# A two-layer trunk whose feature vectors come in one packed tile, with the second x block loaded behind four weight pieces

### Which function is being tuned?

```python
for layer in range(2):            # x (8, 4096, 1024) float32; a core has x[c]
    h = rms_norm(x, mix_norm[layer])
    if layer == 0:                # RG-LRU
        u = h @ w_in                                       # 1024 -> 2048
        gate, xb = gelu(u[..., :1024]), u[..., 1024:]
        xc = causal_conv4(xb, conv_w) + conv_b             # per feature
        r = sigmoid(blockdiag16(xc, w_r) + b_r)            # 16 blocks, 64x64
        i = sigmoid(blockdiag16(xc, w_i) + b_i)
        log_a = 8 * r * log_sigmoid(lam)
        hs = scan(a=exp(log_a), b=sqrt(-expm1(2 * log_a)) * i * xc)   # over time
        x = x + (gate * hs) @ w_out
    else:                         # forgetting attention, 16 heads of 64
        q, k, v, f = split(h @ fox_w_in)
        q, k = rms_norm(q, q_gain), rms_norm(k, k_gain)
        c = cumsum(log_sigmoid(f + b_f))
        x = x + softmax(causal(q @ k.T / 8 + c_t - c_s)) @ v @ fox_w_out
    x = x + relu(rms_norm(x, mlp_norm[layer]) @ w1)**2 @ w2   # 1024 -> 4096 -> 1024
```

### What was edited?

The host packs the ten feature vectors of the recurrent phase into one [128, 80] input, already in the layout of the tile; one DMA loads it. The attention projection gets a [128, 10] input in the same way, the last phase a [128, 8] one. The gate weights come from the host as [128, 1024] with the zeros between their 64x64 blocks, so that the two memsets and the wait for them are gone and two DMAs stand in place of four. In the recurrent phase the second x block is issued after the fourth weight piece; in `fox_project` the first x block is issued ahead of the weights and the second at the end of the loads.

```diff
-def columns(vec):
-    return vec.rearrange("(c p) -> p c", p=128)
...
+        pt = sc.sb("pt", list(par.shape), F32)
+
+        def vec(i):
+            return pt[:, 8 * i:8 * i + 8]
+
+        g2c = vec(0)
...
-        npar = 1
         if lru:
-            npar = 10
...
+            g1c = vec(1)
...
+            cw = pt[:, 16:48].rearrange("p (k c) -> p k c", k=4)
+            cb, brh, bih, clh = vec(6), vec(7), vec(8), vec(9)
...
             @block.sync
             def _(sp):
-                for b in range(2):
-                    sp.dma_start(out=xt[b][:], in_=feature_rows(src, b * T, T)).then_inc(x_in[b], 16)
-                sp.dma_start(out=g2c[:], in_=columns(g2), allow_slow_non_contiguous=True).then_inc(par_in, 16)
-                if lru:
-                    sp.dma_start(out=g1c[:], in_=columns(g1), allow_slow_non_contiguous=True).then_inc(par_in, 16)
-                    for k in range(4):
-                        sp.dma_start(out=cw[:, k, :], in_=columns(conv_w[k, :]),
-                                     allow_slow_non_contiguous=True).then_inc(par_in, 16)
-                    for t, v in ((cb, conv_b), (brh, b_r), (bih, b_i), (clh, lam)):
-                        sp.dma_start(out=t[:], in_=columns(v), allow_slow_non_contiguous=True).then_inc(par_in, 16)
+                sp.dma_start(out=xt[0][:], in_=feature_rows(src, 0, T)).then_inc(x_in[0], 16)
+                sp.dma_start(out=pt[:], in_=par).then_inc(par_in, 16)
+                if not lru:
+                    sp.dma_start(out=xt[1][:], in_=feature_rows(src, T, T)).then_inc(x_in[1], 16)
                 seen = set()
                 for i, (b, kind, k) in enumerate(pieces):
...
                     sp.dma_start(out=ring[i % RING][:], in_=scratch[kind][k][0]).then_inc(ring_in[i % RING], 16)
+                    if lru and i == 3:
+                        sp.dma_start(out=xt[1][:], in_=feature_rows(src, T, T)).then_inc(x_in[1], 16)
...
             @block.vector
...
-                    dve.memset(wrb[:], 0.0).then_inc(wzero, 1)
-                    dve.memset(wib[:], 0.0).then_inc(wzero, 1)
...
-                    dve.wait_ge(par_in, 16 * npar)
+                    dve.wait_ge(par_in, 16)
...
             @block.gpsimd
...
-                    pool.wait_ge(wzero, 2)
-                    for wt, ws in ((wrb, w_r), (wib, w_i)):
-                        v = ws.rearrange("(c two) d e -> two d c e", two=2)
-                        pool.dma_start(out=wt[0:64, :, 0:64], in_=v[0]).then_inc(wgate_in, 16)
-                        pool.dma_start(out=wt[64:128, :, 64:128], in_=v[1]).then_inc(wgate_in, 16)
+                    pool.dma_start(out=wrb[:], in_=w_r).then_inc(wgate_in, 16)
+                    pool.dma_start(out=wib[:], in_=w_i).then_inc(wgate_in, 16)
...
...
+        pt = sc.sb("pt", [128, 10], F32)
+        gcol, gq, gk = pt[:, 0:8], pt[:, 8:9], pt[:, 9:10]
...
             @block.sync
             def _(sp):
+                sp.dma_start(out=xt[0][:], in_=feature_rows(src, 0, T)).then_inc(x_loaded[0], 16)
+                sp.dma_start(out=pt[:], in_=par).then_inc(par_in, 16)
                 for kc in range(8):
                     sp.dma_start(out=wfb[:, kc, :], in_=wf[kc * 128:(kc + 1) * 128, :]).then_inc(w_in, 16)
-                for t, g in ((gq, q_gain), (gk, k_gain)):
-                    for hh in range(2):
-                        sp.dma_start(out=t[hh * 64:(hh + 1) * 64, :],
-                                     in_=g.rearrange("(d one) -> d one", one=1)).then_inc(par_in, 16)
                 sp.dma_start(out=nbf[:], in_=b_f.rearrange("(h one) -> h one", one=1)).then_inc(par_in, 16)
-                sp.dma_start(out=gcol[:], in_=columns(gvec), allow_slow_non_contiguous=True).then_inc(par_in, 16)
-                for b in range(2):
-                    sp.dma_start(out=xt[b][:], in_=feature_rows(src, b * T, T)).then_inc(x_loaded[b], 16)
+                sp.dma_start(out=xt[1][:], in_=feature_rows(src, T, T)).then_inc(x_loaded[1], 16)
...
+def by_feature(*vecs):
+
+    return np.ascontiguousarray(np.concatenate([v.reshape(8, 128).T for v in vecs], axis=1))
+
+
+def two_by_two(w):
+
+    d = np.zeros((8, 2, 64, 2, 64), dtype=np.float32)
+    for i in range(2):
+        d[:, i, :, i, :] = w[i::2]
+    return np.ascontiguousarray(d.reshape(8, 128, 128).transpose(1, 0, 2)).reshape(128, D)
```

More of the change, by code:

```diff
@@ L126, with block_phase @@
 RING = 5
-def block_phase(nc, src, dst, w1, w2, g2, later=(), g1=None, win=None, wout=None, conv_w=None, conv_b=None, w_r=None,
-                b_r=None, w_i=None, b_i=None, lam=None):
+def block_phase(nc, src, dst, w1, w2, par, later=(), win=None, wout=None, w_r=None, w_i=None):
     T = 512
@@ L170, in block_phase @@
         rt = [sc.sb("rt%d" % i, [128, T], BF16) for i in range(2)]
-        g2c = sc.sb("g2c", [128, 8], F32)
+        pt = sc.sb("pt", list(par.shape), F32)
+        def vec(i):
+            return pt[:, 8 * i:8 * i + 8]
+        g2c = vec(0)
         nt = TurnedNorm(sc, 1)
@@ L183, in block_phase @@
         rc = Recast(sc, [(scratch[k][i][0], scratch[k][i][1]) for k, i in casts] + list(later))
-        npar = 1
         if lru:
-            npar = 10
             h1 = sc.sb("h1", [128, 8, T], BF16)
-            g1c = sc.sb("g1c", [128, 8], F32)
+            g1c = vec(1)
             wrb = sc.sb("wrb", [128, 8, 128], BF16)
             wib = sc.sb("wib", [128, 8, 128], BF16)
[L191 to L195, removed]
+            cw = pt[:, 16:48].rearrange("p (k c) -> p k c", k=4)
+            cb, brh, bih, clh = vec(6), vec(7), vec(8), vec(9)
             carry = sc.sb("carry", [128, 8], F32)
@@ L210, in block_phase @@
             wgate_in = sc.sem("wgate_in")
-            wzero = sc.sem("wzero")
             lam_exp = sc.sem("lam_exp")
@@ L339, in _ @@
                     nt.act_rstd(act, 0)
-                    act.wait_ge(par_in, 16 * npar)
-                    act.activation(out=clh[:], in_=clh[:], func=AF.Exp, scale=-1.0).then_inc(lam_exp, 1)
+                    act.wait_ge(par_in, 16)
+                    act.activation(out=clh, in_=clh, func=AF.Exp, scale=-1.0).then_inc(lam_exp, 1)
                     act.wait_ge(lam_exp, 1)
-                    act.activation(out=clh[:], in_=clh[:], func=AF.Ln, bias=1.0).then_inc(lam_exp, 1)
+                    act.activation(out=clh, in_=clh, func=AF.Ln, bias=1.0).then_inc(lam_exp, 1)
                     act.wait_ge(par_ok, 5)
@@ L438, in _ @@
                 if lru:
-                    dve.memset(wrb[:], 0.0).then_inc(wzero, 1)
-                    dve.memset(wib[:], 0.0).then_inc(wzero, 1)
                     dve.memset(carry[:], 0.0).then_inc(par_ok, 1)
                     dve.memset(tails[:], 0.0).then_inc(par_ok, 1)
-                    dve.wait_ge(par_in, 16 * npar)
+                    dve.wait_ge(par_in, 16)
                     for kc in range(8):
                         nt.dve_h(dve, 0, kc, h1[:, kc, :], xt[0][:, kc, :], g1c[:, kc:kc + 1])
-                    dve.tensor_scalar(out=brh[:], in0=brh[:], scalar1=0.5, scalar2=None,
+                    dve.tensor_scalar(out=brh, in0=brh, scalar1=0.5, scalar2=None,
                                       op0=ALU.mult).then_inc(par_ok, 1)
-                    dve.tensor_scalar(out=bih[:], in0=bih[:], scalar1=0.5, scalar2=None,
+                    dve.tensor_scalar(out=bih, in0=bih, scalar1=0.5, scalar2=None,
                                       op0=ALU.mult).then_inc(par_ok, 1)
                     dve.wait_ge(lam_exp, 2)
-                    dve.tensor_scalar(out=clh[:], in0=clh[:], scalar1=-4.0, scalar2=None,
+                    dve.tensor_scalar(out=clh, in0=clh, scalar1=-4.0, scalar2=None,
                                       op0=ALU.mult).then_inc(par_ok, 1)
@@ L637, in gates @@
                     if n == 0:
-                        pe.wait_ge(wgate_in, 64)
+                        pe.wait_ge(wgate_in, 32)
                     pe.wait_ge(xcb_ok, n + 1)
@@ L690, in block_phase, with fox_project @@
         sc.close()
-def fox_project(nc, src, gvec, wf, b_f, q_gain, k_gain, Qs, Ks, Vs):
+def fox_project(nc, src, par, wf, b_f, Qs, Ks, Vs):
     NS = 4
@@ L701, in fox_project @@
         bd = sc.sb("bd", [128, 128], BF16)
-        gq = sc.sb("gq", [128, 1], F32)
-        gk = sc.sb("gk", [128, 1], F32)
+        pt = sc.sb("pt", [128, 10], F32)
+        gcol, gq, gk = pt[:, 0:8], pt[:, 8:9], pt[:, 9:10]
         nbf = sc.sb("nbf", [NH, 1], F32)
@@ L709, in fox_project @@
         nt = TurnedNorm(sc, 1, lnb=True)
-        gcol = sc.sb("gcol", [128, 8], F32)
         xt = [sc.sb("xt%d" % i, [128, 8, T], F32) for i in range(2)]
@@ L835, in _ @@
                 dve.memset(cstate[:], 0.0).then_inc(c_kept, 1)
-                dve.wait_ge(par_in, 16 * 6)
-                dve.tensor_scalar(out=gq[:], in0=gq[:], scalar1=0.125, scalar2=None, op0=ALU.mult).then_inc(par_ok, 1)
+                dve.wait_ge(par_in, 32)
```

(18 more changed lines are left out.)

### What does the profiler show before the change?

The page is one execution under the profiler, slowest core; times in us unless marked ns, Lnnn a source line. Parts: engine busy times, 40 slices in busy tenths (PEclk is TensorE's granted clock), DMA queues, the critical chain, the costliest instruction groups (busy, mean ns, idle before and its releaser), DMA issues. The chain is left out here.

```text
span 4622.4 us, 62290 instructions; the slowest of 8 cores (4589.8 to 4622.4 us)
## 1 busy us (share of the span) xinstructions
PE 3852.7 (83%) x16960; PEld 1677.4 (36%) x16960; DVE 1536.8 (33%) x1853; ACT 2227.4 (48%) x4174; POOL 659.3 (14%) x1246
## 2 busy tenths in 40 slices
PE   0059999999999968886788787787787889999999
PEld 0013444443444423332333333333333334444444
DVE  0044445344344213332343333433333312222221
ACT  0046345335335216665788787787786022222221
POOL 1031122122122014443111111111100000000000
PEclk9979999999999979998799898898898989999999
DMA  9924866956944443332201101101101855555543
GB/s 129 107 84 146 208 155 194 218 151 191 223 156 155 165 161 103 102 84 76 69 24 36 48 24 40 43 24 46 38 24 48 261 206 191 190 190 183 191 164 137
DMA packets 160641, 576.16 MB, mean 125 GB/s; under 512 B 30112, under 2 KB 30880, under 8 KB 118048
## 3 DMA queue, kind: packets, MB, share of 16 engines
q1 hardware_dynamic: 102464, 434.75, 29.2%
q0 software_dynamic: 28480, 78.70, 10.7%
q10 hardware_dynamic: 29376, 58.72, 3.7%
HBM read 539.12 MB, written 129.79 MB: 145 GB/s over the span
## 5 line engine op out<-in xcount | busy, mean ns | idle before, releaser
L1062 ACT ACTIVATE c_pT<-c_pss 128x512 bf16<-128x512 f32 (+3 forms) x2304 | 1088.4, 660 | 263.0 <-PE c_pss L1105 241.3
L1120 PE MATMUL c_pso<-c_pT,c_Vp 128*128 128x512 bf16 (+3 forms) x2304 | 883.0, 386 | 251.1 <-DVE c_oT L1088 201.6
L595 PE MATMUL c_psf<-c_h,c_ring 128*128 128x512 bf16 x4096 | 912.1, 381 | 18.8 <-ACT c_rt L354 11.4
L608 PE MATMUL c_psf<-c_aT,c_ring 128*128 128x512 bf16 x4096 | 920.5, 382 | 0.0
L1105 PE MATMUL c_pss<-c_QT,c_KT 70*128 70x512 bf16 (+3 forms) x2304 | 873.8, 385 | 35.0 <-DMA c_KT<-Ks 35.0
L354 ACT ACTIVATE c_rt<-c_psf 128x512 bf16<-128x512 f32 x512 | 303.7, 597 | 660.8 <-PE c_psf L595 505.1
L595 PEld LDWEIGHTS c_psf<-c_h,c_ring 128*128 128x128 bf16 x4096 | 401.0, 98 | 512.8 <-issue 38.3
L608 PEld LDWEIGHTS c_psf<-c_aT,c_ring 128*128 128x128 bf16 x4096 | 403.3, 98 | 490.0 <-issue 14.3
L1086 DVE RECIPROCAL c_rr<-c_pso 1x512 f32<-1x512 f32 x128 | 428.7, 3349 | 294.9 <-PE c_pso L1120 293.4
L1120 PEld LDWEIGHTS c_pso<-c_pT,c_Vp 128*128 128x128 bf16 x2304 | 235.0, 102 | 711.5 <-issue 600.3
L81 ACT ACTIVATE c_n_sq<-c_xt 128x512 bf16<-128x512 f32 x256 | 154.9, 624 | 589.2 <-PE c_n_stat L90 399.3
(11 more groups left out here) (106 smaller groups left out, 2703.6 us busy)
## 6 DMA issues: line engine op xcount, KB each, us to landing
c_ring<-w1s SPq DMA_DIRECT2D x128, 1024.0 KB, 6.5
c_ring<-w2s SPq DMA_DIRECT2D x128, 1024.0 KB, 5.0
c_xt<-x SPq DMA_DIRECT2D x20, 2048.0 KB, 14.9
c_ring<-wis SPq DMA_DIRECT2D x32, 1024.0 KB, 11.2
c_xt<-x ACTq DMA_DIRECT2D x12, 2048.0 KB, 13.4
w1s<-mlp_w POOLq DMA_DIRECT2D x16, 1024.0 KB, 89.1
w2s<-mlp_w POOLq DMA_DIRECT2D x16, 1024.0 KB, 127.0
c_ring<-wos SPq DMA_DIRECT2D x16, 1024.0 KB, 4.8
```

Of the source, the lines that this page charges most:

```text
L595: ins = pe.matmul(psf[i % 3][:, :], lhsT=wt[:, o0:o0 + 128], rhs=h2[:, kc, :], start=(kc == 0), stop=(kc == 7))
L608: ins = pe.matmul(psf[i % 3][:, :], lhsT=wt[:, fc * 128:(fc + 1) * 128], rhs=aT[:, fc, :], start=(fc == 0), stop=(fc == 31))
L1062: act.activation(out=pT[n % NBUF][:, c0:T], in_=pss[n % NBUF][:, c0:T], func=AF.Exp).then_inc(expd, 1)
L1120: pe.matmul(pso[gi % 2][:, c0:T], lhsT=Vp[(h // 2) % 2][:, kt, v0:v0 + 128], rhs=pT[n % NBUF][:, c0:T], start=(kt == 0), stop=(kt == 4 * q ...
```

### What were the times without the change?

| | |
|---|---|
| median of 3 runs | 4628.98 us (4625.77 to 4876.72) |
| the profiled execution | 4623.91 us, its span 4622.4 us |
| spans of the eight cores | 4589.8 to 4622.4 us |
| granted TensorE clock, by core | 0.940 to 0.945 |
| PE busy | 3852.7 us (83%) |
| ACT busy | 2227.4 us (48%) |
| DVE busy | 1536.8 us (33%) |
| DMA packets under 512 B | 30112 of 160641 |
| 0 to 90 us: PE busy, share of DMA engines | 4.41 us, 0.95 |
| 90 to 180 us: PE busy, share of DMA engines | 0.00 us, 1.00 |
| 180 to 260 us: PE busy, share of DMA engines | 12.42 us, 0.80 |
| 260 to 420 us: PE busy, granted clock | 113.01 us, 0.81 |
| 420 to 800 us: PE busy, granted clock | 366.03 us, 0.98 |

### Did it help?

The edit saved 3.3% of the run time.

The ratio of the changed kernel to the kernel before is 0.9673, with a 95% interval of 0.9633 to 0.9713: 3.3% faster. Leaving out the executions in which one die ran at a lower clock, as the ratio does (they lift the changed kernel's plain median to 4605.13 us), the changed kernel took 4466.23 to 4488.44 us and the kernel before 4625.77 to 4631.01.

What follows compares the result with a forecast made beforehand. The prediction took the first phase's wait for its small parameter vectors as the bound: 4629 - 148 (first phase) - 8 (attention projection) = 4473, stated as 4478 us, range 4435 to 4525; the last phase counted 0 to 2.

Steps and rivals of the forecast that it cites:

- That the first phase waited for its vectors, and that these were slow because 4-byte packets take turns with the casts: First phase: first normalised block waits until 243.18 us for ten small vectors, nine queued in 4-byte packets alternating with weight casts.
- TensorE projects from 52 us: First phase: parameters and norm by about 42 us, first weight piece by about 50, so projection starts near 52.
- The second x block lands near 137 us: First phase: behind four weight pieces ending near 80 us, the block's some 60 us load lands near 137, setting the statistics.
- 52.4 us from the norm statistics of that block to the first MLP matmul: First phase: this stretch keeps its 52.4 us, putting the first MLP matmul at 190 us.
- 190 and 171 were predicted: First MLP matmul: forecast at 190 us instead of 360.76, a gain of 171 us.
- 23 us off for pieces that come slowly among the casts: First phase: 23 us deducted for out and MLP pieces slowed while casts still run, leaving 148 of the 171 gained.
- 148 predicted: First phase: net gain of 148 us, from 171 less 23 for slow weight pieces.
- 8 us in the attention projection, by loading x ahead of the weights: Attention projection: with x first, weights come last and most of a 10 us TensorE wait is hidden: 8 us gained.
- The way to a slower kernel: First phase: pieces and casts delay each other, last MLP casts land over 150 us later, first MLP block waits; near 4645 us.

### Why was the prediction right?

The main cause of the measured 3.3% is the packing of the feature vectors: the first normalised x block waited for them until 243.18 us before, and is begun at 42.29 with the change. With the whole change but the second x block in its old place, the kernel took 0.9707 of the time before; with the second x block moved and the vectors unpacked, 0.9987. What else the first of these runs kept is small: with the gate weights and the attention projection's order as before, the changed kernel took 4475.26 us in one execution, 9.0 more than in its fastest. Point by point:

*That the first phase waited for its vectors, and that these were slow because 4-byte packets take turns with the casts: right.* In the kernel before, the second x block was in at 63 us (issued at 1.6, landed 61.6 later) and the last vector at 243: 180 us for ten loads of 4 KB. With the sixteen MLP casts held back until the vectors were in, the x block was in at 62.5 and the last vector at 94: 32 us. That the DMA engines take turns between the two queues is the reading of this; the run shows that the casts are what delays the vectors. Ten separate loads with a row for each partition were not tried, so how much is owed to the 4-byte packets and how much to the number of loads beside the casts is not told apart. By the Trainium skill, DMA: Bandwidth & Descriptors, section Queues, rings and completion order, each DMA engine serves the queues that have work in turn, a packet at a time; the 32 against 180 us are in keeping with that, and no run here shows the turns themselves. The same page, section Rules for kernel authors, says that a last dimension which is not contiguous becomes one descriptor per element; the traces agree. The kernel before moved 30112 packets under 512 B, the changed kernel 15664, and the changed kernel with the old gate loads put back 17744; so 12368 of them went with the vectors, which hold 12544 values in all phases.

*TensorE projects from 52 us: it came at 46.66.* Vectors and norm were ready at 42.29 (42 predicted), and the first weight piece was in by 46.66 in place of 50.

*The second x block lands near 137 us: near 129, but by an argument with an error in it.* The profile gave 61.6 us to landing for two loads; the prediction read it as a median of 31 and 92, and took 60 us for the second x block by itself. Minimum, median and maximum of those landings are all 61.6: there is one recorded landing behind the row, the second load's, and the block was in at 63 us, 31 after the first. The error did not show in the sum, because behind four weight pieces the block again took 63.6 us from its issue at 65.2; that the landing came within 8 us of the prediction is luck in part. It showed when the x block was put back in front: the projection then started at 82.68 us, not at the 110 expected, and the move proved worth 13.7 us at the first MLP matmul, since 22.3 of the 36.0 us by which it starts the projection earlier are given back, in waits for gate weights (9.0) and for the x block itself (10.4) among them.

*52.4 us from the norm statistics of that block to the first MLP matmul: 52.43.* So the MLP began at 182.07, 178.7 us earlier, where 190 and 171 were predicted.

*23 us off for pieces that come slowly among the casts: right in kind, too small.* From the first MLP matmul of block 0 to that of block 1 it took 199.2 us in place of 171.2, and 2.0 more were lost up to block 2: 30.0 in all, so that 148.7 us remained, with 148 predicted. That these two agree so closely is luck: the MLP began 8 us earlier than predicted and 7 us more were given back. With the eight casts of the second MLP matrix left out the stretch took 171.0 us, the granted clock of the stretch went from 0.92 back to 0.96, and the time was 25.6 us below the change's fastest. A third of the loss is one the prediction did not name: the third x block, whose load took 84.9 us to land in place of 21.0, held the statistics for 11.9 us.

*8 us in the attention projection, by loading x ahead of the weights: 7.9, but not from the order alone.* With the old order put back and the vectors still packed, 5.5 of them went. The rest was luck: the prediction counted nothing for the packed vectors there, and it took the weights to come last, where the trace has VectorE waiting for a 16-element bias issued behind them, until 1548.34 us.

*Gate weights.* The prediction left the new form of the gate weights at nothing. With the old loads put back in the changed kernel the first gate matmul waited 25.2 us in place of 9.0, and the first MLP matmul came 6.4 us later. In the kernel before, where everything waited until 243 us for the vectors, TensorE had no wait for them.

*The way to a slower kernel,* MLP casts that land over 150 us later, did not come about: the slowest cast of the second MLP matrix took 304.3 us from issue to landing in place of 221.7, some 80 us longer, and the waits of TensorE for a weight piece in the first MLP block came to 10.3 us, the longest of them 6.5.

### What carries over to other kernels?

Before a small load is judged by its bytes, look at what else the DMA engines carry at that time and at how many packets it is cut into: 40 KB in 4-byte packets held the start for 180 us beside a stream of casts, 32 us without most of it, and as one load with a row for each partition 5 us. Look also at how long the issuing queue is held: those ten loads kept the weight pieces behind them from being issued until 238 us. When such a wait goes, the stretch behind it moves in among the transfers that had been over by then; take the price of that from the trace (here 30 of 179 us), and look for loads that had been early only because all else was late. Two orders of the same loads are worth little apart from the wait that sets the start: moving the x block gave a ratio of 0.9987 (interval up to 1.0) while the vectors were unpacked, and 13.7 us at the first MLP matmul once they were packed.

### What did the runs show of the hardware that was not expected?

The ten vector loads in 4-byte packets ended shortly behind the cast stream, and not a fixed time after their turn. In the kernel before the slowest cast of the second MLP matrix landed by 237.5 us and the last vector at 243.0; with the second x block, 2 MB, taken from in front of the vectors, by 233.4 and at 234.4; and with the MLP casts held back the last vector was in by 94 us. That the vectors keep step with the casts is a reading of these three.

The loads held the queue that issued them. In the kernel before, beside the casts, one load of 4 KB in 4-byte packets kept SyncE at its issue for up to 52.4 us, and the ten together from 2.18 to 238.05. With the MLP casts held back the last four, issued from 85 us on, took 0.58 to 1.49 us each. The packets of the load itself are not all there is to it: the one load of packed vectors took 0.56 us to issue behind one x block and 23.75 behind two.

The two forms of the gate weights stand in the same queue behind the same four casts, yet the four loads of 64-wide rows let PE start 16.6 us later than the two loads of whole rows (84.68 for 68.11 us). With 64 KB for each load against 256 KB, the bytes can't be the reason. Nor can the memsets that the four loads wait for: the first gate load is issued at 3.92 us in both traces, the last at 5.96 in place of 4.47. What is left is the number of loads and of packets (17744 under 512 B in the whole kernel in place of 15664); no run tried either by itself.
